# Eight attention tiles' LayerNorm over three engines, w_out later, the end shared out

## Chip, cores and metric

The kernel runs on one Trainium2 chip with eight cores. Each core computes one of the eight sequences of the batch with the same program and the same weights, and sends nothing to the others. The metric is the device time in microseconds of the slowest core.

## What is computed

One decoder layer on a sequence of 2048 tokens of 1024 channels. Four sublayers follow one another, each added to `ALPHA` times its input and normalised:

```
h = LN(a*h + 0.5*swiglu(h, w_ffn1))      # tiles 0..15
h = LN(a*h + mixer(h))                   # tiles 16..31
h = LN(a*h + attention(h, mem))          # tiles 32..47
h = LN(a*h + 0.5*swiglu(h, w_ffn2))      # tiles 48..63
swiglu(h) = (silu(h @ w_in[:, :2816]) * (h @ w_in[:, 2816:])) @ w_out
LN(z) = (z - mean(z)) / sqrt(var(z) + 1e-5) * gain + shift
```

## The kernel before

**Tiles.** A tile is 128 tokens by 1024 channels, numbered `g` from 0 to 63 as above; `n` counts the tiles in the order `SEQ` in which they are normalised. Their float32 sums stand in four buffers, `zt[n % 4]`. The 16 mixer tiles and the first attention tiles overlap in time: the last mixer tiles (28 to 31) are computed between attention tiles 32 to 39, and the first four steps of the last feed-forward part (its "gate" steps) stand between attention tiles too.

**Order of the work.** Nothing is scheduled at run time. Each piece of work is a generator (`ln_norm_dve`, `att_exp_act`, ...) that yields a planned time before each instruction, and `weave` merges the generators of one engine by those times, once, when the program is built. The times come from tables (`LN`, `ATT`, `PACE`) relative to marks such as `t_end(g)`, the planned end of a tile's sum, and `F2`, the planned start of the fifth gate step of the last feed-forward part. Every engine then runs its list strictly in order, and semaphores hold it where an input isn't there. An instruction that waits holds all behind it on its engine; this is so for the queues of SyncE (SP) and GpSimd (POOL) too, which start the transfers.

**LayerNorm of an attention tile.** VectorE adds the sublayer's product from PSUM to the scaled residual in two halves (L689), takes statistics of each half (L729) and joins them to mean and variance (L735). GpSimd makes 1/sqrt(var) in two small instructions (L753, L755). VectorE then makes two passes over 128x1024 float32: subtract the mean and multiply by the gain (L794), multiply by 1/sqrt(var) and add the shift (L799). GpSimd casts the result to bf16 (L812) into one of two buffers `nb`, SP stores the float32 tile (L677) and starts a DMA transpose of the bf16 one (L822) into the 2048-token operand `xt` that the next matmuls read. A cast waits until the transpose of the tile two places earlier has landed.

**Attention on ScalarE.** Per tile it makes four exponentials (L2139), waits for VectorE's reciprocals (L2152), normalises in four instructions (L2160), and, after TensorE's transposes (L581), copies these from PSUM (L2183; tiles 32 to 39). For tiles 40 to 47 a DMA transpose on SP (L2196) does that.

**The last feed-forward part.** The first four gate steps read the transposed tiles 32 to 35; the fifth (at `F2`) is the first to read tiles 36 to 39, so it waits for the transpose of tile 39. The weights `w_in` come through four buffers (L1440), `w_out` in 22 transfers of 256 KB (L1452) that cast float32 to bf16; both are started by GpSimd. `w_out` is first used by sums on VectorE planned 92 us behind `F2`, and by TensorE from about 175 us behind `F2`.

**The end.** The last pair of tiles, 62nd and 63rd in order, is summed from seven products (P1, V1, R1, V2, R2, P2, V3). VectorE does most of the sums from PSUM, GpSimd two sums per pair from SBUF (L1405, L1409), and VectorE normalises: L794 and L799 for the last but one tile, two halves of both passes (L787, L790) for the last.

## Time and profile before

| | |
|---|---|
| Time, median of three runs | 1278.68 us (1277.39 to 1280.91) |
| The profiled execution's own time | 1280.57 us |
| Its span, slowest core (core 0) | 1279.0 us |
| Spans of the eight cores | 1266.5 to 1279.0 us |
| TensorE busy | 1218.8 us (95%) |
| VectorE, ScalarE, GpSimd busy | 870.1, 471.1, 288.2 us |

The span runs from a core's first instruction to its last; the execution's own time adds what lies around it, 1.6 us here. Trace times are counted from the start of the span. An engine that is busy 95% of the span can only be helped in its idle rest, so that what matters is where TensorE stands still, what it waits for there, and how long the work runs on after its last matmul.

### The profile page before, as it was taken

Reading aid. Unit: us, or ns where it says so; the run is one execution under the profiler, and the core shown is the slowest. Engines: PE = TensorE matmul, PEld = TensorE weight load, DVE = VectorE, ACT = ScalarE, POOL = GpSimd, SP = SyncE. Lnnn points to the kernel's source line nnn. Section 1 sums busy time; section 2 is a strip of 40 time slices with the busy share of each in tenths; the row PEclk is TensorE's granted clock in tenths of the full one; section 3 lists DMA queues with packets and bytes.
Section 4 is the critical chain, followed back from the end, with each engine's and each line's share of the span. In section 5 each row is a group of like instructions: output and inputs, shape, how many; then the busy total and the mean of one; then the engine's idle time right before and its main releaser. Section 6 shows DMA issues by size and latency. Waiting matters only on the chain.

```text
span 1279.0 us, 22473 instructions; the slowest of 8 cores (1266.5 to 1279.0 us)
## 1 busy us (share of the span) xinstructions
PE 1218.8 (95%) x6183; PEld 583.8 (46%) x6303; DVE 870.1 (68%) x1352; ACT 471.1 (37%) x981; POOL 288.2 (23%) x475
## 2 busy tenths in 40 slices
PE   5999999999999999999998989899999999999995
PEld 4444445545544444444444444344444444444442
DVE  2876655645565665588787898666676686767786
ACT  1454501145553005635363544322211234444321
POOL 2352220000000102232333442212311242000142
PEclk9999999999999999999999999999999999999998
DMA  8899999598776956344478579999985432555131
GB/s 161 133 142 155 170 209 213 124 165 145 144 142 146 212 136 158 105 125 99 125 183 218 155 181 208 178 178 175 185 142 132 112 119 67 83 91 92 67 132 66
DMA packets 124901, 184.59 MB, mean 144 GB/s; under 512 B 79472, under 2 KB 83568, under 8 KB 122224
## 3 DMA queue, kind: packets, MB, share of 16 engines
q0 software_dynamic: 25920, 89.21, 41.4%
q1 hardware_dynamic: 98576, 92.89, 26.7%
q8 instruction: 59, 0.97, 0.3%
q10 hardware_dynamic: 288, 1.05, 0.3%
q14 instruction: 58, 0.48, 0.1%
HBM read 202.45 MB, written 39.39 MB: 189 GB/s over the span
## 4 chain that ended last, share of the span: by engine, by line
PE 80%; DMA 6%; DVE 5%; issue 5%; ACT 2%; POOL 1%; SPq 0%; DVEq 0%; ACTq 0%; POOLq 0%
PE ps L573 33%; PE ps L1077 26%; PE ps L1206 12%; PE ps L1324 6%; DMA k2s<-arena 3%; DMA arena<-arena 1%; DMA arena<-wf_in 1%; DMA arena<-x 1%; DMA out<-arena 1%; DVE arena L1809 1%; PE ps L581 1%; PE ps L930 1%; DVE arena L799 1%; DVE arena L689 0%; DVE arena L729 0%
## 5 line engine op out<-in xcount | busy, mean ns | idle before, releaser
L573 PE MATMUL ps<-arena 128*128 128x512 bf16 (+2 forms) x2568 | 536.3, 363 | 17.9 <-ACT arena L2183 4.9
L573 PEld LDWEIGHTS ps<-arena 128*128 128x128 bf16 x2624 | 248.1, 98 | 290.0 <-issue 25.4
L1077 PE MATMUL ps<-arena 128*128 128x512 bf16 x1643 | 369.0, 379 | 7.6 <-ACT arena L1110 3.3
L1077 PEld LDWEIGHTS ps<-arena 128*128 128x128 bf16 x1680 | 163.4, 98 | 198.5 <-issue 9.0
L1206 PE MATMUL ps<-arena 128*128 128x512 bf16 x688 | 153.9, 379 | 0.8
L1440 POOL DMA_DIRECT2D arena<-wf_in x87 | 47.1, 542 | 398.7 <-PE ps L1077 241.0
L1324 PE MATMUL ps<-arena 128*128 128x512 bf16 (+1 forms) x616 | 133.3, 375 | 0.9 <-DVE arena L1356 0.3
L794 DVE SCALAR_TENSOR_TENSOR arena<-arena 128x1024 f32<-128x1024 f32 x63 | 80.8, 1282 | 47.4 <-POOL arena L755 47.3
L1206 PEld LDWEIGHTS ps<-arena 128*128 128x128 bf16 x704 | 68.6, 98 | 80.6 <-issue 0.5
L689 DVE SCALAR_TENSOR_TENSOR arena<-arena,ps 128x512 f32<-128x512 f32 x96 | 65.5, 682 | 56.0 <-PE ps L1206 39.8
L1324 PEld LDWEIGHTS ps<-arena 128*128 128x128 bf16 x627 | 61.1, 98 | 72.7 <-issue 1.8
L799 DVE SCALAR_TENSOR_TENSOR arena<-arena 128x1024 f32<-128x1024 f32 x63 | 81.7, 1297 | 2.6 <-DVE arena L794 2.4
L956 ACT ACTIVATE arena<-ps 128x512 f32<-128x512 f32 x44 | 26.3, 597 | 147.5 <-PE ps L573 147.4
L1031 DVE TENSOR_TENSOR arena<-arena 128x512 bf16<-128x512 bf16 x60 | 26.4, 441 | 74.3 <-PE ps L1077 53.6
L729 DVE BATCH_NORM_STATS2 arena<-arena 128x6 f32<-128x512 f32 x98 | 67.7, 691 | 12.3 <-DVE arena L689 10.1
L753 POOL TENSOR_SCALAR arena<-arena 128x1 f32<-128x1 f32 x50 | 16.0, 320 | 210.3 <-DVE arena L735 210.2
L1150 ACT ACTIVATE arena<-ps 128x512 f32<-128x512 f32 x60 | 35.8, 597 | 65.3 <-PE ps L1077 65.3
L1124 ACT ACTIVATE arena<-ps 128x512 f32<-128x512 f32 x60 | 35.8, 597 | 63.4 <-PE ps L1077 59.5
L1168 DVE TENSOR_TENSOR arena<-arena,ps 128x512 f32<-128x512 f32 x60 | 41.2, 686 | 22.9 <-PE ps L1077 22.6
L974 DVE SCALAR_TENSOR_TENSOR arena<-arena,ps 128x512 bf16<-128x512 f32 x56 | 38.5, 687 | 18.3 <-PE ps L573 13.5
L1185 DVE SCALAR_TENSOR_TENSOR arena<-arena 128x512 bf16<-128x512 f32 x60 | 43.0, 717 | 10.6 <-DVE arena L1168 10.2
L1176 DVE SCALAR_TENSOR_TENSOR arena<-arena 128x512 bf16<-128x512 f32 x60 | 41.5, 691 | 12.3 <-ACT arena L1150 11.9
(163 smaller groups left out, 1183.4 us busy)
## 6 DMA issues: line engine op xcount, KB each, us to landing
arena<-wf_in POOLq DMA_DIRECT2D x87, 512.0 KB, 7.5
resid<-arena SPq DMA_DIRECT2D x48, 512.0 KB, 5.2
arena<-resid SPq DMA_DIRECT2D x48, 512.0 KB, 4.3
arena<-wf_out POOLq DMA_DIRECT2D x44, 256.0 KB, 8.0
arena<-x SPq DMA_DIRECT2D x18, 512.0 KB, 7.6
out<-arena SPq DMA_DIRECT2D x15, 512.0 KB, 2.9
arena<-lngb POOLq DMA_DIRECT2D x12, 512.0 KB, 8.2
arena<-wmi POOLq DMA_DIRECT2D x4, 1024.0 KB, 13.3
```

Of the source, the lines that this page charges most:

```text
L573: ins = e.matmul(out, l, r, start=(i == 0), stop=(i == n - 1))
L689: e.scalar_tensor_tensor(zt[n % 4][:, cs], zt[n % 4][:, cs], ALPHA, ps(key), ALU.mult, ALU.add).then_inc(free(key), 1)
L729: e.bn_stats(moments[n % 2][:, 6 * nh:6 * nh + 6], zt[n % 4][:, nh * 512:nh * 512 + 512]).then_inc(sem("ln_mom"), 1)
L794: e.scalar_tensor_tensor(z, z, s[:, 0:1], g_by, ALU.add if n in ACT_STATS else ALU.subtract, ALU.mult).then_inc(sem("ln_cen"), 1)
L799: e.scalar_tensor_tensor(z, z, s[:, 3:4], s_by, ALU.mult, ALU.add).then_inc(sem("ln_out"), 1)
L1077: ins = e.matmul(ps(key), left[:, k, :], right[:, k, :], start=(k == 0 and name in ("sP1", "sP7")), stop=(k == 3), skip_group_check=True)
L1168: e.tensor_tensor(u2(q), u2(q), ps(key), ALU.add).then_inc(free(key), 1)
L1176: e.scalar_tensor_tensor(H[:, hslot(f, DJ[f, half] + q), TG:2 * TG], sg[0], 0.5, u4(q), ALU.mult, ALU.mult).then_inc(sem("s_h1"), 1)
L1185: e.scalar_tensor_tensor(H[:, hslot(f, DJ[f, half] + q), 0:TG], r1(q), 0.5, u2(q), ALU.mult, ALU.mult).then_inc(sem("s_h0"), 1)
L1206: ins = e.matmul(ps(key), H[:, hslot(f, j), t0:t0 + 128], wo[:, j, nh * 512:(nh + 1) * 512], start=(j == 0), stop=(j == JC - 1), skip_grou ...
L1324: ins = e.matmul(out, left[:, sm, :], right[:, m, n0:n1], start=(m == 0 and (name in ("P1", "V1", "R1") or k[0] == "ylast")), stop=(m == 1 ...
L1440: e.dma_start(out=wi[ld % 4].rearrange("p k n -> p (k n)"), in_=wf_in_d[f][ld % JC]).then_inc(sem(f"f{f}_wi{ld % 4}"), 16)
```

## The change

Five edits are made together. TensorE's list of instructions is the same as before.

1. **LayerNorm of tiles 32 to 39.** VectorE still makes the statistics, and then one tiny instruction that negates the mean. ScalarE adds that to the whole tile (centres it), GpSimd multiplies it by the gain, and VectorE makes the second pass alone. The store, cast and transpose are planned about one microsecond later.
2. **w_out.** Its 22 transfers were planned from 28 us before `F2` at 7.2 us from one another, and are now planned from 5 us behind `F2` at 6.2 us.
3. **The end.** The last tile but one is centred by ScalarE, multiplied by the gain on GpSimd in two halves, and passed once by VectorE in two halves. The subtraction of P2 goes through a ScalarE copy with the sign turned and a GpSimd sum. One GpSimd sum (L1409) of the last pair goes to VectorE. The last two tiles are stored in four halves.
4. **The start.** The first two tiles of `x` are each loaded by SP and ScalarE's queue in halves, and not one by each; the loads of the third and fourth wait for both halves.
5. **Residual loads** are planned right behind the store of the tile whose buffer they take.

```diff
+SPLIT = range(32, 40)
+LN_SPLIT = dict(cen=3.3, gain=3.9, nrm=7.8, store=8.9, nb=9.7, tr=10.5)
...
+    if g in SPLIT:
+        return t_end(g) + LN_SPLIT.get(what, LN.get(what))
...
-                at = max(need - 14.0, t_end(SEQ[n - 4]) + 6.3 if n >= 4 else 0.0)
+                at = max(need - 14.0, ln_at(SEQ[n - 4], "store") + 0.05 if n >= 4 else 0.0)
...
-                e.dma_start(out=zt[tt], in_=x_d[tt * 128:(tt + 1) * 128, :]).then_inc(sem(f"x_first{tt}"), 16)
+            for tt in range(2):
+                yield -100.0 + 0.1 * tt
+                e.dma_start(out=zt[tt][:, 0:512], in_=x_d[tt * 128:(tt + 1) * 128, 0:512]).then_inc(sem(f"x_first{tt}"), 16)
+            yield -97.0
+            e.wait_ge(sem("x_first0"), 32)
+            e.dma_start(out=zt[2], in_=x_d[256:384, :]).then_inc(sem("x_first2"), 16)
 
...
+                if n == 62:
+                    for k, (m, c) in enumerate(((62, 0), (63, 0), (63, 1), (62, 1))):
+                        rows = slice((SEQ[m] % 16) * 128, (SEQ[m] % 16) * 128 + 128)
+                        e.wait_ge(sem("ln_out"), 63 + k)
+                        e.dma_start(out=out_d[rows, 512 * c:512 * c + 512], in_=zt[m % 4][:, 512 * c:512 * c + 512]).then_inc(
+                            sem(f"z_store{m % 4}"), 16)
+                    return
...
+                if g in SPLIT:
+                    e.wait_ge(sem("ln_var"), made)
+                    e.tensor_scalar(warm[:, n % 4:n % 4 + 1], stat[n % 4][:, 0:1], -1.0, None, ALU.mult).then_inc(
+                        sem("att_mean"), 1)
+                if n == 62:
+                    e.wait_ge(sem("ln_var"), made)
+                    e.tensor_scalar(zsum[:, 2:3], stat[n % 4][:, 0:1], -1.0, None, ALU.mult).then_inc(sem("last_mean"), 1)
 
...
+        def ln_split_act(e):
+
+            for k, g in enumerate(SPLIT):
+                yield ln_at(g, "cen")
+                n = AT[g]
+                e.wait_ge(sem("att_mean"), k + 1)
+                e.activation(zt[n % 4], zt[n % 4], AF.Identity, bias=warm[:, n % 4:n % 4 + 1]).then_inc(sem("att_cen"), 1)
+
+        def ln_split_pool(e):
+            for k, g in enumerate(SPLIT):
+                yield ln_at(g, "gain")
+                n = AT[g]
+                e.wait_ge(sem("att_cen"), k + 1)
+                e.wait_ge(sem("ln_gain2a"), 16)
+                e.tensor_tensor(zt[n % 4], zt[n % 4], gain2, ALU.mult).then_inc(sem("att_gain"), 1)
...
+        def ln_last_act(e):
+
+            yield ln_at(SEQ[62], "std") + 0.1
+            e.wait_ge(sem("last_mean"), 1)
+            e.activation(zt[62 % 4], zt[62 % 4], AF.Identity, bias=zsum[:, 2:3]).then_inc(sem("last_cen"), 1)
...
+        def ln_last_pool(e):
+            z = zt[62 % 4]
+            for c, at in enumerate((ln_at(SEQ[62], "nrm"), ln_at(63, "std") + 0.1)):
+                yield at
+                cs = slice(512 * c, 512 * c + 512)
+                e.wait_ge(sem("last_cen"), 1)
+                e.wait_ge(sem("ln_gain3"), 16)
+                e.tensor_tensor(z[:, cs], z[:, cs], gain[:, cs], ALU.mult).then_inc(sem("last_gain"), 1)
...
+                if n == 62:
+                    yield ln_at(SEQ[63], "var") + 0.2
+                    e.wait_ge(sem("ln_rstd"), n + 1)
+                    e.wait_ge(sem("last_gain"), 1)
+                    e.wait_ge(sem("ln_shift3"), 16)
+                    e.scalar_tensor_tensor(z[:, 0:512], z[:, 0:512], s[:, 3:4], s_by[:, 0:512], ALU.mult, ALU.add).then_inc(
+                        sem("ln_out"), 1)
+                    continue
+                if g in SPLIT:
+                    yield ln_at(g, "nrm")
+                    e.wait_ge(sem("ln_rstd"), n + 1)
+                    e.wait_ge(sem("att_gain"), g - SPLIT[0] + 1)
+                    e.wait_ge(sem(f"ln_shift{name}"), 16)
+                    e.scalar_tensor_tensor(z, z, s[:, 3:4], s_by, ALU.mult, ALU.add).then_inc(sem("ln_out"), 1)
+                    continue
...
+                    z, s, cs = zt[62 % 4], stat[62 % 4], slice(512, 1024)
+                    e.wait_ge(sem("last_gain"), 2)
+                    e.scalar_tensor_tensor(z[:, cs], z[:, cs], s[:, 3:4], s_by[:, cs], ALU.mult, ALU.add).then_inc(sem("ln_out"), 1)
...
-                yield t_end(g) + LN["tr"]
+                yield ln_at(g, "tr")
...
+            yield t_prod(1, 3, "P2") + PR + 0.1
+            key = ("P2", 1, 3)
+            e.wait_ge(full(key), after(key))
+            e.wait_ge(free(("V1", 1, 3)), after(("V1", 1, 3)))
+            e.activation(sg[0], ps(key), AF.Identity, scale=-1.0).then_inc(sem("p2_neg"), 1)
...
+                    if n == 7:
+                        e.wait_ge(free(k), after(k))
+                        e.tensor_tensor(za[:, 0:512], za[:, 0:512], sg[1], ALU.add).then_inc(sem("z_a0"), 1)
...
+                    if n == 7:
+                        e.wait_ge(sem("p2_neg"), 1)
+                    ins = e.scalar_tensor_tensor(zb[:, 0:512], zb[:, 0:512], ALPHA, ps(k), ALU.mult, ALU.add)
+                    if n < 7:
+                        e.wait_ge(sem("z_b1"), n + 1)
+                        ins = e.tensor_tensor(zb[:, 512:1024], zb[:, 512:1024], ps(k), ALU.subtract)
+                    ins.then_inc(free(k), 1)
...
+                    if (half, p) == (1, 3):
+                        yield t_prod(half, p, "P2") + PR + 0.8
+                        e.wait_ge(sem("z_b1"), 8)
+                        e.wait_ge(free(("V2", half, p)), after(("V2", half, p)))
+                        e.wait_ge(sem("p2_neg"), 1)
+                        e.tensor_tensor(zb[:, 512:1024], zb[:, 512:1024], sg[0], ALU.add).then_inc(sem("p2_added"), 1)
...
-                    yield F2 + (7.2 * j - 28.0 if j < 18 else 7.0 * j - 26.0)
+                    yield F2 + (5.0 + 6.2 * j if j < 18 else 9.0 + 6.0 * j)
```

On ScalarE, around the first of the eight centrings; before, `L2160` is the normalising of attention tile 33's weights, `L2183` the copy of its transposes, `L2139` an exponential of tile 34, `L2078` and `L2024` are the mixer's:

```order
L2160 ACTIVATE arena<-arena 128x256 x2
L2078 ACTIVATE arena<-ps 128x512
L2183 ACTIVATE arena<-ps 128x1024
L2139 ACTIVATE arena<-ps,arena 128x256 x3
L2024 ACTIVATE arena<-ps 128x512
L2139 ACTIVATE arena<-ps,arena 128x256
L2160 ACTIVATE arena<-arena 128x256 x4
```

and in the changed kernel, where `L2243`, `L2266`, `L2222`, `L2161` and `L2107` are these instructions and `L797` is the centring of tile 32:

```order
L2243 ACTIVATE arena<-arena 128x256 x2
L2161 ACTIVATE arena<-ps 128x512
L2266 ACTIVATE arena<-ps 128x1024
L797 ACTIVATE arena<-arena 128x1024
L2222 ACTIVATE arena<-ps,arena 128x256 x3
L2107 ACTIVATE arena<-ps 128x512
L2222 ACTIVATE arena<-ps,arena 128x256
L2243 ACTIVATE arena<-arena 128x256 x4
```

The centring stands behind the copy and ahead of tile 34's exponentials, and nothing else has moved.

On GpSimd, from shortly before `F2` on, before; `L753` and `L755` are the small statistics, `L812` the casts of tiles 38 and 39, `L607` and `L608` load the gain and the shift:

```order
L1452 DMA arena<-wf_out 128x1024
L607 DMA arena<-lngb 128x1024
L608 DMA arena<-lngb 128x1024
L812 CAST arena<-arena 128x1024
L1452 DMA arena<-wf_out 128x1024
L753 TENSOR_SCALAR arena<-arena 128x1
L755 TENSOR_TENSOR arena<-arena 128x1
L812 CAST arena<-arena 128x1024
L1452 DMA arena<-wf_out 128x1024
L753 TENSOR_SCALAR arena<-arena 128x1
L755 TENSOR_TENSOR arena<-arena 128x1
L1452 DMA arena<-wf_out 128x1024
```

and in the changed kernel, where `L805` is the gain of tile 39, `L876` the casts of tiles 38 to 40, `L1523` a load of `w_in` and `L1535` the first of `w_out`:

```order
L876 CAST arena<-arena 128x1024
L768 TENSOR_SCALAR arena<-arena 128x1
L770 TENSOR_TENSOR arena<-arena 128x1
L805 TENSOR_TENSOR arena<-arena 128x1024
L876 CAST arena<-arena 128x1024
L768 TENSOR_SCALAR arena<-arena 128x1
L770 TENSOR_TENSOR arena<-arena 128x1
L876 CAST arena<-arena 128x1024
L1523 DMA arena<-wf_in 128x2048
L768 TENSOR_SCALAR arena<-arena 128x1
L770 TENSOR_TENSOR arena<-arena 128x1
L1535 DMA arena<-wf_out 128x1024
```

The `w_out` transfers of the first piece are gone from here; the first now stands behind a load of `w_in` that waits for the fifth gate step.

On VectorE, at the end; before, from the R2 sum of the last pair (`L1374`), with `L1378` and `L1380` on P2, `L794` the first pass of the last tile but one and `L1392` the sums of V3:

```order
L1374 SCALAR_TENSOR_TENSOR arena<-arena,ps 128x512
L729 BN_STATS arena<-arena 128x6
L735 BN_AGGR arena<-arena 128x2
L1378 SCALAR_TENSOR_TENSOR arena<-arena,ps 128x512
L1380 TENSOR_TENSOR arena<-arena,ps 128x512
L722 BN_STATS arena<-arena 128x6 x2
L794 SCALAR_TENSOR_TENSOR arena<-arena 128x1024
L1392 TENSOR_TENSOR arena<-arena,ps 128x256
L1394 BN_STATS arena<-arena 128x6
L1392 TENSOR_TENSOR arena<-arena,ps 128x256
L1394 BN_STATS arena<-arena 128x6
L735 BN_AGGR arena<-arena 128x2
```

and in the changed kernel, where `L1446` is the sum that GpSimd had and `L750` negates the mean:

```order
L1443 SCALAR_TENSOR_TENSOR arena<-arena,ps 128x512
L1446 TENSOR_TENSOR arena<-arena 128x512
L737 BN_STATS arena<-arena 128x6
L743 BN_AGGR arena<-arena 128x2
L750 TENSOR_SCALAR arena<-arena 128x1
L1452 SCALAR_TENSOR_TENSOR arena<-arena,ps 128x512
L730 BN_STATS arena<-arena 128x6 x2
L1468 TENSOR_TENSOR arena<-arena,ps 128x256
L1470 BN_STATS arena<-arena 128x6
L1468 TENSOR_TENSOR arena<-arena,ps 128x256
L1470 BN_STATS arena<-arena 128x6
L743 BN_AGGR arena<-arena 128x2
```

The pass over 128x1024 and the subtraction of P2 have left the piece between the first and the last join of statistics; a sum of 128x512 and the tiny instruction have come in.

## Rows read from the trace of the kernel before

**Rows 1.** Spans of the cores: the one whose trace is shown.

```profile
core 0: 1279.0 us, clock 0.993
```

**Rows 2.** Core 0, TensorE's waits: total us, times, longest us.

```profile
PE ps L573 <- DMA arena<-arena: 4.8, 3, 3.1
...
PE ps L916 <- DMA arena<-wf_in: 1.6, 1, 1.6
...
PE ps L581 <- ACT arena L2160: 1.3, 1, 1.3
```

**Rows 3.** Core 6, TensorE's waits, the same columns.

```profile
PE ps L573 <- DMA arena<-arena: 9.5, 1, 9.5
```

**Rows 4.** Core 0, TensorE in order of time, 780 to 835 us.

```profile
809.02 3.61 PE L573 MATMUL ps<-arena 128*128 128x512 bf16 x16 [1.09 <-DMA arena<-arena]
815.73 19.55 PE L573 MATMUL ps<-arena 128*128 128x512 bf16 x81 [3.10 <-DMA arena<-arena]
```

**Rows 5.** Core 0, chain of waits: start us, us, what.

```profile
805.45 9.72 DMA arena<-arena
```

**Rows 6.** Core 0, stretches: us, busy by engine, PEclk, DMA share, GB/s.

```profile
800.00:805.00 5.00, 4.95 (x24) 2.29 (x24) 4.11 (x8) 0.56 (x2) 1.63 (x3) 1.00 1.20 212
...
815.00:820.00 5.00, 4.27 (x12) 1.69 (x14) 0.63 (x1) 0.60 (x1) 0.00 (x0) 0.66 1.12 306
```

**Rows 7.** Core 0, transposes of L822 issued from 690 to 785 us.

```profile
DMA to landing us min/median/max: 3.0/4.4/7.0
```

**Rows 8.** Core 0, the transpose of L822 issued at 805.5 us.

```profile
DMA to landing us min/median/max: 9.7/9.7/9.7
```

**Rows 9.** Core 0, GpSimd in order of time, 690 to 860 us.

```profile
785.58 0.63 POOL L1452 DMA_DIRECT2D arena<-wf_out  x1
...
802.15 1.04 POOL L812 CAST arena<-arena 128x1024 bf16<-128x1024 f32 x1 [5.85 <-DMA arena<-arena]
...
810.73 0.53 POOL L1452 DMA_DIRECT2D arena<-wf_out  x1 [0.31 <-issue]
```

**Rows 10.** Core 0, VectorE in order of time, 692 to 832 us.

```profile
716.25 0.21 DVE L735 BATCH_NORM_AGGREGATE arena<-arena 128x2 f32<-128x12 f32 x1 [0.17 <-DVE arena L729]
...
794.98 0.21 DVE L735 BATCH_NORM_AGGREGATE arena<-arena 128x2 f32<-128x12 f32 x1 [0.17 <-DVE arena L729]
...
798.76 1.28 DVE L799 SCALAR_TENSOR_TENSOR arena<-arena 128x1024 f32<-128x1024 f32 x1
```

**Rows 11.** Core 0, ScalarE in order of time, 692 to 832 us.

```profile
715.09 0.47 ACT L2139 ACTIVATE arena<-ps,arena 128x256 bf16<-128x256 f32 x1 [0.56 <-DVE arena L2113]
...
719.51 1.71 ACT L2160 ACTIVATE arena<-arena 128x256 bf16<-128x256 bf16 x4 [0.79 <-DVE arena L2152]
```

**Rows 12.** Core 0, TensorE in order of time, 700 to 740 us.

```profile
722.01 0.61 PE L581 MATMUL ps<-arena 128*128 128x128 bf16 x8
```

**Rows 13.** Core 0, ScalarE's groups by line.

```profile
L774 ACT ACTIVATE arena<-arena 128x1024 bf16<-128x1024 f32 x14 | 16.1, 1149 | 11.9 <-POOL arena L745 11.9
```

**Rows 14.** Core 0, L1405, a GpSimd sum of 128x512 f32.

```profile
L1405 POOL TENSOR_TENSOR arena<-arena x8: 1258/2182/2183, 1001.6 to 1256.7; 128x512 f32<-128x512 f32 x8
```

**Rows 15.** Core 0, L799 from 700 to 800 us.

```profile
L799 DVE SCALAR_TENSOR_TENSOR arena<-arena x12: 1273/1284/1905, 710.6 to 798.8; 128x1024 f32<-128x1024 f32 x12
```

**Rows 16.** Core 0, all engines in order of time, the end.

```profile
1262.42 0.69 DVE L729 BATCH_NORM_STATS2 arena<-arena 128x6 f32<-128x512 f32 x1 [1.58 <-POOL arena L1409]
...
1263.99 0.68 DVE L1380 TENSOR_TENSOR arena<-arena,ps 128x512 f32<-128x512 f32 x1
...
1265.45 1.27 DVE L794 SCALAR_TENSOR_TENSOR arena<-arena 128x1024 f32<-128x1024 f32 x1
...
1268.60 0.26 DVE L735 BATCH_NORM_AGGREGATE arena<-arena 128x2 f32<-128x24 f32 x1 [0.17 <-DVE arena L1394]
...
1270.96 0.75 DVE L787 SCALAR_TENSOR_TENSOR arena<-arena 128x512 f32<-128x512 f32 x1 [0.90 <-POOL arena L755]
...
1273.34 0.75 DVE L790 SCALAR_TENSOR_TENSOR arena<-arena 128x512 f32<-128x512 f32 x1
```

More of the change, by code:

```diff
@@ L796, in ln_norm_dve @@
                 yield ln_at(g, "nrm")
-                e.wait_ge(sem("ln_cen"), n + 1)
+                e.wait_ge(sem("ln_cen"), n + 1 - sum(SEQ[m] in SPLIT for m in range(n)))
                 e.wait_ge(sem(f"ln_shift{name}"), 16)
@@ L1377, in pair_res_dve @@
                     e.wait_ge(full(k), after(k))
-                    e.scalar_tensor_tensor(zb[:, 0:512], zb[:, 0:512], ALPHA, ps(k), ALU.mult, ALU.add)
-                    e.wait_ge(sem("z_b1"), n + 1)
-                    e.tensor_tensor(zb[:, 512:1024], zb[:, 512:1024], ps(k), ALU.subtract).then_inc(free(k), 1)
+                    if n == 7:
[5 more added lines that the diff above has]
+                    ins.then_inc(free(k), 1)
                     k = ("V3", half, p)
@@ L1387, in pair_res_dve @@
                         continue
-                    e.wait_ge(free(("P2", half, p)), after(("P2", half, p)))
+                    e.wait_ge(sem("p2_added"), 1)
                     for c, kc in enumerate((k, ("ylast", 0))):
```

35 lines of the change are left out of this document (14 added, 21 removed).

## The prediction

> **What bounds the kernel now.** TensorE's list is the same before and after, so I look only for time in which TensorE stands still, and for what runs behind its last matmul. First the spans: the trace shown is of the slowest core [rows 1], and its sum is made against that span. Then TensorE's waits. On core 0 the largest that any edit touches is 4.8 us on DMA, in three pieces [rows 2]; on core 6 it is one piece of 9.5 us [rows 3], and the other six cores have it too. In order of time core 0's are a wait of 1.09 us before the matmuls at 809.02 and one of 3.10 us before those at 815.73 [rows 4], the fifth gate step, `F2`. The chain of waits says what ended last there: a transfer from SBUF to SBUF that was issued at 805.45 and took 9.72 us [rows 5], the transpose of tile 39. The wait costs more than itself: in 815 to 820 us the granted clock is 0.66 of full speed [rows 6], between the two levels of 1.2 and 2.4 GHz, which is 0.34 x 5 = 1.7 us of matmul time. It is back at 1.00 in the stretch behind.
>
> Why was the transpose late? Between 690 and 785 us ten transposes of this line landed in 4.4 us at the median and 7.0 at most [rows 7]; this one needed 9.7 [rows 8]. The 16 DMA engines were loaded with 1.20 of their time in 800 to 805 us and 1.12 in 815 to 820 [rows 6]: packets queue. Five `w_out` transfers were issued from 785.58 to 810.73 us, and the cast of tile 39 at 802.15 itself had stood 5.85 us behind an earlier transpose [rows 9], though VectorE had ended the tile's pass at 798.76 + 1.28 = 800.04 [rows 10]. So two transposes in a row, both slow, make tile 39 late.
>
> **w_out moved.** The five transfers leave this stretch; the rest of it (residual loads and stores, transposes, the loads of gain and shift) stays. At the 4.4 us of [rows 7] the tile's chain would be: pass ends 800.0, cast 1.04 us, queue of SP some 2 us, transpose 4.4: 807.6. At the 7.0 us of the same row it is 810.2. TensorE reaches the fifth gate step at 815.73 - 3.10 - 1.09 = 811.5. So the whole of 1.09 + 3.10 + 1.7 = 5.9 us can go. I add what edit 1 does to tile 39: from its statistics at 794.98 + 0.21 [rows 10] the old way took 4.85 us to the end of the pass. The new one takes the negated mean and hand-overs 0.5, centring 1.15 (the nearest row is a ScalarE pass over the same shape, [rows 13]), hand-over 0.15, gain 2 x 1.26 = 2.5 to 2 x 2.18 = 4.4 (twice a GpSimd sum of half the width, smallest and median, [rows 14]), the pass 1.4: 5.7 to 7.6 us, 0.9 to 2.8 us later. The landing is then at 808.5 to 813.0, at worst 1.5 us late. I take 0.9 us of stall and lost clock as left: **-5.0 us**, bounds -5.9 and -2. The later transfers come at 6.2 us and not 7.2, the last 135 us behind `F2`; the first user, planned 92 us behind it, finds its six loaded by 5 + 31 = 36, and the four sums find theirs with over 20 us to spare. This costs nothing while `w_in` stays in time; if not, see the rivals.
>
> **Attention tiles on three engines.** VectorE gives up 8 passes of 1.28 us and takes 8 tiny instructions at about 0.2: 8.6 us less work, but TensorE waits for VectorE there only through short waits, as the 1.3 us behind L2160 [rows 2], so at most 1.3 us of it is gain. Against it stands ScalarE's order. The centring of tile 32 is ahead of tile 34's exponentials and waits for statistics that end at 716.25 + 0.21 [rows 10]. With 0.5 for the mean it runs from 717.0 to 718.1; the exponentials had begun at 715.09 [rows 11]. Three of them, a copy of 0.6 and the fourth then end near 720.5, the normalising begins near 720.9 and not at 719.51, and ends at 722.6. TensorE's transposes, which need it, came at 722.01 [rows 12]: 0.6 to 0.7 us of stall. For tile 33 the centring again comes some 2 us into the exponentials, but VectorE's queue had held the reciprocals longer than that. Over the eight I take **+0.5 us** net, bounds -1.3 and, if every centring came out whole at TensorE, 8 x 1.15 = +9.2.
>
> Queued behind the waiting centring are exponentials, behind these the release of two PSUM banks; behind the gain on GpSimd are the statistics of the next tile, casts, and the `w_in` loads for the first gate steps, which have over 10 us until they are used.
>
> The multiply on GpSimd can hold VectorE up. L799, 1.28 us at the median, once took 1.91 [rows 15], beside a GpSimd pass over two SBUF tensors: 0.63 us lost. Taking that once for each tile, 5 us of VectorE's 8.6 are given back, none of it in the sum. The Trainium skill (SBUF — State Buffer, "SBUF: two separate sides") says that a VectorE instruction with two SBUF inputs and a GpSimd one that reads SBUF hold a shared port pair one at a time, for the whole instruction. By that rule a multiply of 2.5 us could hold VectorE for 2.5 us each time, 20 us in all, and the edit would lose more than it frees; the row's 0.63 agrees with its kind, not with that size, since most of what VectorE does beside the multiply reads PSUM.
>
> **The end.** Before: statistics of half a tile wait 1.58 us for GpSimd (1262.42), the P2 subtraction 0.68, the first pass of the last tile but one 1.27, the join of the last tile's statistics at 1268.60, its first pass at 1270.96, the last one at 1273.34 + 0.75 = 1274.1 [rows 16]. After: the sum that VectorE takes over (0.7 and hand-over) saves 0.6 of the 1.58; 0.68 and 1.27 leave; the tiny mean comes in with 0.3; the join is 0.6 + 0.6 + 1.2 - 0.3, some 1.9 to 2.1 us earlier. The sum on P2 by GpSimd (copy 0.6, sum 1.3 from 1262.1) ends at 1264.1, before VectorE wants it. At the other side one more half pass of 0.75 follows the last tile's, and the second GpSimd half (1.26 and up, [rows 14]) runs beside four VectorE passes over SBUF and may hold them by its own length. So the end is 2.1 - 0.75 = 1.35 us earlier to 0.1 earlier: **-0.8 us**.
>
> **Start and residual loads.** The same bytes go through the same engines; the first matmuls on core 0 waited 1.6 us for `w_in` [rows 2], which no half-load brings forward, and an earlier third tile could push it back. I take **0**, bounds -0.7 and +0.7. The residual loads keep their order but for one swap: 0.
>
> **Sum.** -5.0 + 0.5 - 0.8 = -5.3 us on a span of 1279.0, which is 1273.7. The profiled execution took 1280.57, 1.9 above the median of the three; against the median, 1278.68 - 5.3 = **1273.4 us**.
>
> **Rivals.**
> - *The transpose stays late* (0.18). The gain and shift loads and the transposes themselves may fill the engines without `w_out`, and tile 39 comes up to 2.8 us later. For it: five transfers are a part of the load only. Against: from 690 to 785 us none took over 7.0 us. Half of the 5.9 is then left: 1276.3.
> - *ScalarE becomes the bound between 712 and 800 us* (0.09), the other side. The centring waits for statistics that VectorE delivers late, and the next tile's exponentials, normalising and transposes follow it. Its price is 1.15 us plus the wait, 2.4 to 3.0 us at tiles 32 and 33; at seven tiles 17 us against -6.7 of the rest gives 1289; it decides from about 10.5 us lost there, 1.5 a tile. Against: the normalising mostly has several us before TensorE's transposes, so that I would see one or two tiles pay, not seven. Four paying 2.5 give 1282.
> - *The port takes VectorE's gain back* (0.06): each multiply holds VectorE 2.5 us, the tile sums leave PSUM late and TensorE waits. 8 x (2.5 - 1.1) = 11 us more on a nearly full engine, about half of it at TensorE: 1279.
> - *w_in late behind F2* (0.07). The first `w_out` transfer now stands between two loads of `w_in` that the gate steps behind `F2` need soon, and the spacing is closer. The room is some 4 us; two stalls of 1.5 us and the clock give 1277.
>
> **Numbers.** The forecast has 0.60. Between two measurements of this kernel about 0.3% (3.8 us) can be told from no change, so faster begins at 1274.8. The forecast's own range is 1270 to 1276: core 6's 9.5 us may be the slowest core's in other runs and go whole, and the slowest core's scatter was 3.5 us in three runs. With the rivals the range is 1268.5 to 1279.5. Faster holds most of the forecast's cases and a few of the first rival's: 0.60; same 0.30; slower 0.10.
>
> **What the changed profile would show.** Right: no DMA wait of over 1 us before the fifth gate step and PEclk 1.00 there; tile 39's transpose landing in under 8 us; VectorE some 8 us less busy from 712 to 803 us; one or two new waits of TensorE's transposes on ScalarE of under 1 us each; the last tile's join two us earlier behind TensorE's last matmul, but the last pass only about one. Wrong: new waits of L581's successors on ScalarE at most tiles, a gain multiply near 4.4 us with long VectorE passes beside it, or a `w_in` wait behind `F2`.

## The result: slower by 1%, and the profile after

The changed kernel took 1299.83 us (median of four runs, 1287.47 to 1308.24) against 1279.8 us before: ratio 1.0099, 95% interval 1.0055 to 1.0144. Forecast was 1273.4 us and a ratio of 0.996. In some executions of most kernels, the one before too, cores of one die ran at a lower clock throughout and took from 1300 to over 1500 us; ratios and core figures here leave these out, and with them executions over 1.5% above the fastest of their kernel, such as the changed kernel's 1308.24, in which only single cores were late (1306.7 and 1291.1 us the latest).

The profiled execution took 1299.14 us. First its spans by core, against 1266.5 to 1279.0 us before:

```profile
core 0: 1271.3 us, clock 0.993
core 1: 1273.6 us, clock 0.996
core 2: 1274.0 us, clock 0.994
core 3: 1270.1 us, clock 0.995
core 4: 1269.1 us, clock 0.996
core 5: 1272.9 us, clock 0.995
core 6: 1297.6 us, clock 0.986
core 7: 1271.9 us, clock 0.994
```

Seven cores are about where the forecast put the slowest one (1273.7), and one is 24 us behind them. The metric is the slowest. TensorE's waits on core 6 and, behind them, on core 0 (total us, times, longest):

```profile
PE ps L577 <- DMA arena<-arena: 20.1, 3, 18.4
...
PE ps L577 <- ACT arena L2222: 3.5, 3, 2.3
```

```profile
PE ps L577 <- ACT arena L2266: 4.9, 3, 1.7
PE ps L577 <- ACT arena L2222: 3.5, 3, 2.3
PE ps L577 <- ACT arena L2107: 2.6, 2, 1.4
...
PE ps L577 <- DVE arena L697: 1.6, 1, 1.6
```

Here L577 is a matmul, L2222 an exponential, L2266 the copy of an attention tile's transposes, L2107 an instruction of the mixer and L697 VectorE's sum of a tile. Two things are new against [rows 2, 3]. Every core now waits for the exponentials (L2222, 3.5 us) and for VectorE's tile sum (L697, 1.6 us), and core 6 has a wait of 18.4 us on DMA. The stall before the fifth gate step is gone: core 0 has one wait of 0.55 us there, no core one over 0.95, and the clock that stood at 0.66 in [rows 6] stays full. TensorE in order of time on core 0 and its stretches:

```profile
812.95 22.39 PE L577 MATMUL ps<-arena 128*128 128x512 bf16 x101 [0.55 <-DMA arena<-arena]
```

```profile
800.00:805.00 5.00, 4.95 (x24) 2.27 (x24) 4.48 (x8) 1.70 (x4) 1.04 (x1) 1.00 1.18 233
...
815.00:820.00 5.00, 5.00 (x25) 2.23 (x23) 3.29 (x5) 0.37 (x1) 2.07 (x4) 1.00 1.01 258
```

**The long wait of core 6** ends with the matmuls at 881.20:

```profile
881.20 9.00 PE L577 MATMUL ps<-arena 128*128 128x512 bf16 x29 [18.40 <-DMA arena<-arena]
```

SyncE's queue in order of time on this core (L886 is the transpose of a normalised tile, L2279 that of attention weights), and two stretches of it (PEclk, DMA share and GB/s are the last three columns):

```profile
830.93 1.73 SPq L2279 DMA_TRANSPOSE arena<-arena  x1
...
834.09 13.72 SPq L886 DMA_TRANSPOSE arena<-arena  x1
847.96 10.63 SPq L2279 DMA_TRANSPOSE arena<-arena  x1
...
860.06 22.57 SPq L886 DMA_TRANSPOSE arena<-arena  x1
```

```profile
825.00:830.00 5.00, 4.95 (x24) 2.25 (x23) 1.96 (x4) 3.81 (x13) 2.04 (x3) 1.00 1.56 43
...
875.00:880.00 5.00, 0.00 (x0) 0.00 (x0) 0.00 (x0) 0.00 (x0) 0.00 (x0) 0.50 0.82 136
```

To issue a transpose of L886 takes 1.9 us in the median of core 0's whole run; here single issues take 10.6 to 22.6 us, and the next ones stand behind them. The other seven cores have the same congestion in a mild form: there the L886 issued between 827 and 833 us takes 3.5 to 8.1 us, while in the kernel before those issued between 822 and 836 us took 2.4 to 4.8 on all eight. On core 6 the first stretch that stands out is 825 to 830 us: engines busy with 1.56 of their time move 43 GB/s. Around that time GpSimd issued `w_in` at 820.39, `w_out` at 822.14, `w_in` at 827.40 and `w_out` at 828.91. TensorE then needs a transpose from this queue and stands; the granted clock is 0.60 in 865 to 870 us and 0.50 from there until after the matmuls have begun again.

**The waits near 770 us** are on all cores. ScalarE and then TensorE in order of time, core 0:

```profile
768.19 1.15 ACT L797 ACTIVATE arena<-arena 128x1024 f32<-128x1024 f32 x1 [1.54 <-DVE arena L746]
769.25 0.46 ACT L2222 ACTIVATE arena<-ps,arena 128x256 bf16<-128x256 f32 x1
```

```profile
766.42 1.67 PE L577 MATMUL ps<-arena 128*128 128x512 bf16 x7 [1.43 <-ACT arena L2107]
770.39 5.95 PE L577 MATMUL ps<-arena 128*128 128x512 bf16 x19 [2.31 <-ACT arena L2222]
```

The centring waits 1.54 us for VectorE's negated mean (L746) and runs 1.15 us; the exponentials, and the banks they free, stand behind it. ScalarE waits so for VectorE at seven centrings of eight, and VectorE then for ScalarE, with its reciprocals (L2235). ScalarE's and VectorE's waits, 690 to 830 us:

```profile
ACT arena L797 <- DVE arena L746: 13.7, 7, 4.0
```

```profile
DVE arena L2235 <- ACT arena L2222: 15.3, 10, 3.0
```

Before, the reciprocals waited 4.1 us in this stretch.

To sum both effects I take TensorE's idle time in three stretches: stretch less PE busy, mean of the eight cores' rows. One such row, core 6 after, for the last stretch:

```profile
850.00:1000.00 150.00, 130.97 (x586) 58.79 (x597) 86.44 (x124) 28.08 (x66) 28.31 (x51) 0.93 1.02 156
```

Idle us / PEclk; in the last column mean and, in brackets, the core that idles most:

| kernel | 700 to 780 | 790 to 850 | 850 to 1000 |
|---|---|---|---|
| before | 8.2 / 1.000 | 5.1 / 0.963 | 0.2 (0.7) |
| after | 11.8 / 0.985 | 0.6 / 1.000 | 2.5 (19.0) |

So `w_out`'s move gave 4.5 us of idle time and 0.037 x 60 = 2.2 us of clock on the mean core; the split took 3.6 and 0.015 x 80 = 1.2; one core lost 19. That each part has its own cause rests on the runs of the parts below: e2 (the new plan alone) has 0.6 us in the second stretch, k1 (the split alone) 11.8 us in the first.

**The end.** From TensorE's last matmul to the end of the span it was 14.4 us on every core before and is 13.1 to 13.2 after. VectorE and GpSimd, core 0, in order of time:

```profile
1260.13 0.26 DVE L743 BATCH_NORM_AGGREGATE arena<-arena 128x2 f32<-128x24 f32 x1 [0.17 <-DVE arena L1470]
...
1262.04 1.66 DVE L848 SCALAR_TENSOR_TENSOR arena<-arena 128x512 f32<-128x512 f32 x1 [0.91 <-POOL arena L770]
...
1265.99 0.75 DVE L855 SCALAR_TENSOR_TENSOR arena<-arena 128x512 f32<-128x512 f32 x1
```

```profile
1261.89 1.26 POOL L820 TENSOR_TENSOR arena<-arena 128x512 f32<-128x512 f32 x1
```

The last tile's first half pass (L848) took 1.66 us beside GpSimd's multiplication and 0.74 alone: held for 0.9 of its 1.26 us. The Trainium skill (SBUF — State Buffer, "SBUF: two separate sides") has such a pair take the shared port in turn, whole instruction by whole instruction, the one that starts first ahead; by that L848 would have waited from 1262.04 to 1263.15, 1.1 us, and this row agrees to within 0.2.

### The profile page after: what moved, and what is told of

Same layout as the page of the kernel before. It is cut to its first block, busy times and chain, and to the rows that moved or that the text cites. A ratio compares the mean times of both kernels' runs of the same rounds, so it can differ in the third digit from the quotient of the medians.

```text
span 1297.6 us, 22533 instructions; the slowest of 8 cores (1269.1 to 1297.6 us)
## 1 busy us (share of the span) xinstructions
PE 1220.9 (94%) x6183; PEld 583.3 (45%) x6303; DVE 860.8 (66%) x1353; ACT 480.7 (37%) x991; POOL 307.2 (24%) x485
## 4 chain that ended last, share of the span: by engine, by line
PE 79%; DVE 5%; DMA 5%; issue 5%; ACT 2%; POOL 2%; SPq 1%; DVEq 0%; ACTq 0%; POOLq 0%
PE ps L577 31%; PE ps L1141 28%; PE ps L1270 12%; PE ps L1388 6%; DMA arena<-arena 3%; SPq L886 1%; DMA arena<-wf_in 1%; DMA arena<-x 1%; PE ps L994 1%; DVE arena L697 1%; DVE arena L737 1%; PE ps L585 1%; POOL arena L805 1%; ACT arena L2222 1%; DVE arena L1338 0%
## 5 line engine op out<-in xcount | busy, mean ns | idle before, releaser
L577 PE MATMUL ps<-arena 128*128 128x512 bf16 (+2 forms) x2568 | 539.6, 364 | 38.2 <-DMA arena<-arena 20.1
L577 PEld LDWEIGHTS ps<-arena 128*128 128x128 bf16 x2624 | 248.5, 98 | 313.0 <-issue 50.5
L1523 POOL DMA_DIRECT2D arena<-wf_in x87 | 46.8, 539 | 391.1 <-PE ps L1141 239.5
L697 DVE SCALAR_TENSOR_TENSOR arena<-arena,ps 128x512 f32<-128x512 f32 x96 | 65.4, 682 | 81.2 <-PE ps L1270 40.6
L858 DVE SCALAR_TENSOR_TENSOR arena<-arena 128x1024 f32<-128x1024 f32 x54 | 69.5, 1286 | 44.0 <-POOL arena L770 43.9
L863 DVE SCALAR_TENSOR_TENSOR arena<-arena 128x1024 f32<-128x1024 f32 x54 | 68.9, 1276 | 2.2 <-DVE arena L858 2.2
L1249 DVE SCALAR_TENSOR_TENSOR arena<-arena 128x512 bf16<-128x512 f32 x60 | 43.0, 716 | 10.6 <-DVE arena L1232 10.6
```

Of the source, the lines that this page charges most:

```text
L577: ins = e.matmul(out, l, r, start=(i == 0), stop=(i == n - 1))
L697: e.scalar_tensor_tensor(zt[n % 4][:, cs], zt[n % 4][:, cs], ALPHA, ps(key), ALU.mult, ALU.add).then_inc(free(key), 1)
L858: e.scalar_tensor_tensor(z, z, s[:, 0:1], g_by, ALU.add if n in ACT_STATS else ALU.subtract, ALU.mult).then_inc(sem("ln_cen"), 1)
L863: e.scalar_tensor_tensor(z, z, s[:, 3:4], s_by, ALU.mult, ALU.add).then_inc(sem("ln_out"), 1)
L1249: e.scalar_tensor_tensor(H[:, hslot(f, DJ[f, half] + q), 0:TG], r1(q), 0.5, u2(q), ALU.mult, ALU.mult).then_inc(sem("s_h0"), 1)
L1523: e.dma_start(out=wi[ld % 4].rearrange("p k n -> p (k n)"), in_=wf_in_d[f][ld % JC]).then_inc(sem(f"f{f}_wi{ld % 4}"), 16)
```

## Experiments

Seventeen kernels; x2b is x2 run once more for its profile. T1 was: `w_out` packed behind the fifth gate step makes the long waits of single cores. T2: the split itself costs, in e1 to e4 through the later transposes of tiles 32 to 39, afterwards through ScalarE's order. T3: the start in halves. "Cores" is the median span of all cores over a kernel's executions, "slowest" the median of their slowest core. The kernels ran on five chips, and each ratio is against before on the same chip; before had 1273.7 to 1275.2 and 1278.5 to 1282.2 there. A figure such as "+7.5" is the difference of "cores" to before on the same chip.

| kernel | ratio (95%) | cores | slowest |
|---|---|---|---|
| e1_wout_back | 1.0086 (1.0054–1.0118) | 1281.5 | 1289.3 |
| e2_wout_only | 1.0038 (0.9992–1.0083) | 1270.6 | 1288.4 |
| e3_wout_pace69 | 1.0081 (1.0032–1.0129) | 1278.4 | 1293.6 |
| e4_wout_pace48 | 1.0144 (1.0086–1.0202) | 1281.6 | 1303.3 |
| k1_split_only | 1.0064 (1.0035–1.0092) | 1281.2 | 1286.1 |
| k2_rest_only | 1.0004 (0.9976–1.0032) | 1272.1 | 1279.2 |
| k3_early_three | 1.0044 (1.0009–1.0079) | 1268.2 | 1284.9 |
| e5_after_early_three | 1.0012 (0.9978–1.0046) | 1273.9 | 1278.9 |
| x1_centre_behind_exp | 1.0003 (0.9975–1.0032) | 1278.0 | 1283.0 |
| x2_split_36_39 | 1.0038 (1.0005–1.0072) | 1282.0 | 1286.4 |
| x3_rest_later | 1.0046 (1.0015–1.0077) | 1279.4 | 1285.1 |
| x4_centre_only_later | 1.0084 (1.0049–1.0119) | 1282.6 | 1288.8 |
| c2_five_early | 0.9963 (0.9933–0.9992) | 1271.2 | 1278.4 |
| c3_early3_late12 | **0.9937** (0.9906–0.9968) | 1267.2 | 1274.2 |
| m1_change_mended | 1.0000 (0.9968–1.0031) | 1275.0 | 1279.0 |
| m2_plan_only | 0.9979 (0.9946–1.0012) | 1269.2 | 1276.4 |
| c4_early3_late18 | 0.9983 (0.9949–1.0017) | 1267.2 | 1278.5 |

**Which part?** e1 is the change with the old plan of `w_out`, e2 the kernel before with the new one, e3 and e4 the change at another spacing.

```diff
-yield F2 + (5.0 + 6.2 * j if j < 18 else 9.0 + 6.0 * j)      # the change; e2 adds only this line to before
+yield F2 + (7.2 * j - 28.0 if j < 18 else 7.0 * j - 26.0)    # e1
+yield F2 + 5.0 + 6.9 * j                                     # e3
+yield F2 + 5.0 + 4.8 * j                                     # e4
```

> The changed kernel with the old plan of w_out alone (from 28 us before F2, 7.2 us apart); everything else as changed. Theory T1 (w_out is packed too closely behind F2: with w_in, transposes and residual traffic it loads the DMA engines to their limit, and now and then the queue of transposes grows until TensorE waits 10 to 20 us on one or two cores): the long waits behind F2 are gone, the wait before the fifth gate step is back with 4 to 7 us, median 1274 to 1280, no core over 1288. Rival T2 (the later LayerNorm of tiles 32 to 39 shifts SP's queue so that transposes meet): long waits stay, median 1290 to 1300. Rival T3 (the start in halves brings it about): the same as T2.

> The kernel before with the new plan of w_out alone (from 5 us behind F2, 6.2 us apart). T1: most cores at 1270 to 1274, one or two of each execution 10 to 30 us above, median 1285 to 1300. T2 and T3: no such cores, median 1272 to 1275.

> The changed kernel with w_out from 5 us behind F2 as changed, but 6.9 us apart to the end (the last planned at 150 us behind F2, 5 to 7 us before the sums that need it). T1: fewer and shorter long waits, median 1273 to 1288. T2 and T3: as the changed kernel, 1290 to 1300.

> The changed kernel with w_out 4.8 us apart from 5 us behind F2 (the last at 106 us). T1, as a dose: more cores wait and for longer, median over 1300. T2 and T3: no worse than the changed kernel, 1290 to 1300, since the same transfers are made.

e2: the cores' median falls by 4.0 us and the slowest core's rises by 8: in its profile three cores wait 13.8, 7.8 and 14.3 us between 850 and 875. e4 is worse still. That fits T1, though e4's interval overlaps the change's. Something else stands in e2's profile that T1 does not name: on four further cores TensorE waits 2.2 to 3.4 us for `w_in` near 932 us, the prediction's last rival (with the old plan k2 has such a wait on one core, 3.5 us), and on two of the jammed ones another 4.3 and 5.1 us near 965. In e4 `w_in` comes late on five cores, by 2.5 to 8.1 us. So the packed `w_out` delays two of its neighbours, transposes and `w_in`. e1 no theory expected: the long waits are gone, but with the old plan the ratio is hardly better than the change's (1.0086 against 1.0099), since now all cores are slow (median 1281.5, against 1273.0 for the change). In e3 core 0 still waits 4.7 us for a transpose near 880, and there is another wait, on all cores but one, 3 to 5.5 us near 980: VectorE waits for `w_out`, which at 6.9 us ends 150 us behind the step. "Over 20 us to spare" in the prediction held at 6.2 us only. VectorE on core 5:

```profile
984.03 0.69 DVE L1305 TENSOR_TENSOR arena<-arena 128x1024 bf16<-128x1024 bf16 x1 [9.72 <-DMA arena<-wf_out]
```

**The parts alone.** k1 is the split on the kernel before. k2 is start, residual loads and end without split (`SPLIT = range(0)`, old plan). k3 is before with another plan, e5 the change with a similar one:

```diff
+yield F2 + (7.0 * j - 40.0 if j < 3 else 5.0 + 6.9 * (j - 3))   # k3
+yield F2 + (0.4 * j - 30.0 if j < 3 else 5.0 + 6.8 * (j - 3))   # e5
```

> The kernel before with the split LayerNorm of tiles 32 to 39 alone; w_out, start, end and residual loads as before. Theory T2 (the split itself costs TensorE time, because ScalarE's centring passes push the four exponentials of the next tile back): the waits of matmuls for the exponentials (3.5 us) and for VectorE's half sum (1.6 us) that every core showed after the change come back here, the 1.3 us wait for ScalarE's normalising goes, the granted clock falls once near 770 us (about 1.6 us), and the stall before the fifth gate step stays at 4 to 5 us: +4 to +6 us, ratio 1.003 to 1.005. Rival (what made the version with the old w_out plan slow was the start or the end): 0.999 to 1.001.

> The changed kernel with the split LayerNorm switched off (no tile in it) and the old w_out plan: start in halves, residual loads and the shared-out end stay. Theory T2 (the split is what costs): the end gives back its 0.8 us and nothing else moves, -0.5 to -1.5 us, ratio 0.999 to 1.000. Rival (start or end cost): 1.003 to 1.006.

> The kernel before, with only w_out's plan changed: three transfers at 40, 33 and 26 us ahead of the fifth gate step, none between there and 5 us behind it, then 6.9 us apart (last at 129 us behind it). Theory T1 (what hurts is only a w_out transfer next to the transpose of tile 39, and w_out packed closer than before behind the fifth step): the stall of 4 to 5 us goes on all cores, the spacing behind it is nearly that of before (7.2 us), so few cores get long waits: -3 us, ratio 0.997 to 0.998, at most one core in ten above 1285 us. Rival (any of w_out displaced behind the fifth step makes the queue of transposes late, whatever the spacing): as with the moved plan alone, 1.002 to 1.006, one core in five above 1285 us.

> The changed kernel with three w_out transfers put where its DMA engines stood idle, 30 us ahead of the fifth gate step, and the other nineteen 6.8 us apart from 5 us behind it. T1 with T2: the long waits behind the fifth step become rare, the split's 4 to 6 us stay, and the gone stall gives 4 to 5 us back: ratio 0.999 to 1.003. Rival (w_out behind the fifth step hurts whatever its spacing): 1.006 to 1.010 as the changed kernel.

k1 settles e1: the split alone adds 7.5 us to the median core. T2's mechanism stands, its sum was short, because the stall at the fifth step also grew. In k1 and the x kernels L2170 is the exponential, L693 the sum of a tile, L798 GpSimd's multiplication and L811 VectorE's second pass. k1's first two stretches on core 0, and TensorE there:

```profile
700.00:780.00 80.00, 67.61 (x398) 33.11 (x404) 57.68 (x96) 45.40 (x128) 42.62 (x45) 0.98 0.68 169
790.00:850.00 60.00, 52.97 (x233) 23.42 (x236) 37.19 (x56) 19.24 (x57) 18.09 (x25) 0.94 0.92 184
```

```profile
772.45 7.85 PE L577 MATMUL ps<-arena 128*128 128x512 bf16 x28 [2.30 <-ACT arena L2170]
...
805.42 4.75 PE L577 MATMUL ps<-arena 128*128 128x512 bf16 x11 [4.82 <-DMA arena<-arena]
...
823.61 6.63 PE L577 MATMUL ps<-arena 128*128 128x512 bf16 x30 [2.00 <-DMA arena<-arena]
```

A second wait like the last of these, 1.85 us or more, stands on six of eight cores; before, the longest beside the main one was 1.1 on core 0. Means of the cores: idle 11.8 / clock 0.988 and 6.7 / 0.929, which is 3.6 + 1.0 + 1.6 + 2.0 = 8.2 us over before. k2 excludes T3, the residual loads and the end as causes of a loss of this size; its profile has the end's gain of 1.25 us (13.2 us behind the last matmul), which is less than the ratio's interval can show. In k3 the median core is 5.5 us faster, T1's gain, but one core in fourteen is above 1285 us and the ratio is the rival's. Its profiled core 0 repeats core 6 of the change:

```profile
849.34 18.26 SPq L822 DMA_TRANSPOSE arena<-arena  x1
```

e5 came out as T1 with T2 had it: the split's waits stay in 700 to 780 us (11.7 us idle in the mean), the stall at the fifth step shrinks to 2.2, and the one makes up for the other.

**Why the split costs.** All on k1 (old plan). x1 moves centring and all that follows, x3 all but the centring and multiplication, x4 only these; the residual loads stand behind the stores, which moves no instruction in k1. x2 splits four tiles.

```diff
-LN_SPLIT = dict(cen=3.3, gain=3.9, nrm=7.8, store=8.9, nb=9.7, tr=10.5)
+LN_SPLIT = dict(cen=5.9, gain=6.5, nrm=9.4, store=10.5, nb=11.3, tr=12.1)   # x1
+LN_SPLIT = dict(cen=3.3, gain=3.9, nrm=9.4, store=10.5, nb=11.3, tr=12.1)   # x3
+LN_SPLIT = dict(cen=5.9, gain=6.5, nrm=7.8, store=8.9, nb=9.7, tr=10.5)     # x4
+SPLIT = range(36, 40)                                                       # x2, x2b
```

> The split LayerNorm alone on the kernel before, w_out as before, but ScalarE's centring is planned behind the next tile's four exponentials, not ahead of them (what follows it moves 1.6 us later; the residual loads stand behind the stores, as in the change). Theory T2 (the centring ahead of the exponentials holds TensorE, 3.5 us of waits and the clock's dip near 770 us): these waits are gone, while the transpose of tile 39 ends later and the stall before the fifth gate step grows from 4.8 to 6 or 7 us; sum +5 to +7 us, ratio 1.004 to 1.006. Rival (only the later end of the LayerNorm costs, the waits for the exponentials are an exchange for waits that would come anyway): 1.008 or more.

> As the split alone, but only for tiles 36 to 39; tiles 32 to 35 keep the two VectorE passes. T2: the waits for the exponentials and for VectorE near 750 and 770 us and the dip of the clock there are gone (5 us), the longer stalls before and behind the fifth gate step (4 to 5 us and 2 to 3 us) stay: +2 to +4 us, ratio 1.002 to 1.003. Rival (the cost lies wholly in tiles 36 to 39): 1.006 as with all eight tiles.

> The split alone with the centring where the change has it (ahead of the exponentials), and VectorE's second pass, store, cast and transpose planned 1.6 us later. T2 (ScalarE waits for the mean with the exponentials behind it): the cost stays, ratio 1.005 to 1.008, matmuls wait again for the exponentials near 770 us. Rival (VectorE's second pass stood too early and held the sums behind it): 1.000 to 1.002.

> The split alone with only the centring and GpSimd's multiplication planned 2.6 us later, behind the four exponentials; VectorE's second pass, store, cast and transpose as in the change. T2: most of the cost goes, as with everything later: ratio 0.999 to 1.003. Rival (the place of VectorE's second pass decides; here it waits 2.6 us longer for GpSimd than in the change): 1.006 to 1.010.

> The split for tiles 36 to 39 alone, once more for its profile. Theory T2: no wait of 2 us for the exponentials near 770 us and no dip of the clock there, but a longer stall before the fifth gate step than the kernel before has (4 us or more on most cores, with the clock's fall behind it). Rival: its loss is spread over small waits of TensorE at each of the four tiles.

x1 leaves 2.9 of the 7.5 us, and its ratio shows no loss: no wait for exponentials, clock 1.000 in 700 to 780 us, and the stall at the fifth step does not grow as I had expected (4.2 us idle, 0.978). x3 leaves 4.9 us over before: with the centring ahead of the exponentials TensorE still waits 2.4 to 3.8 us for them (3.5 in k1). But x4 gains nothing on k1 (8.1 us over before), against T2: there VectorE's second pass stands where it stood and waits for GpSimd. VectorE's waits, 690 to 830 us, in x4 and then in k1:

```profile
DVE arena L811 <- POOL arena L798: 14.0, 5, 3.4
```

```profile
DVE arena L811 <- POOL arena L798: 1.7, 2, 1.1
```

So both orders count: on each of the two engines the split instruction must stand where its input is ready. x1 is not free of loss either. VectorE's second pass still waits for GpSimd there, and the sums behind it make TensorE wait, 3.5 to 3.7 us on every core (1.6 in k1, 4.8 to 5.8 in x4, 0.3 to 0.5 before). x1, core 0, 690 to 830 us:

```profile
DVE arena L811 <- POOL arena L798: 9.3, 4, 2.8
...
PE ps L577 <- DVE arena L693: 3.5, 5, 0.9
```

No run has a plan in which neither engine waits. x2 costs 6.9 us on the median core, as much as all eight tiles: against T2 its profile (x2b, one run, 1291.25 us) shows the wait for the exponentials near 770 us. It follows the centring of tile 37 (766.95 us, after 1.6 us of waiting for the mean), so that I had put it down to the wrong tiles; tiles 32 to 35 add the wait for VectorE's sum near 750 and 0.6 us to the median core. TensorE on core 2:

```profile
769.15 1.34 PE L577 MATMUL ps<-arena 128*128 128x512 bf16 x4 [2.37 <-ACT arena L2170]
...
801.51 8.81 PE L577 MATMUL ps<-arena 128*128 128x512 bf16 x26 [4.17 <-DMA arena<-arena]
```

**Where w_out belongs.** c2, c3, c4 are k2 with other plans; m2 is before with c3's plan; m1 is the whole change with x1's numbers and c3's plan.

```diff
+yield F2 + (4.0 * j - 40.0 if j < 5 else 20.0 + 6.8 * (j - 5))    # c2
+yield F2 + (7.0 * j - 40.0 if j < 3 else 12.0 + 6.7 * (j - 3))    # c3, m1, m2
+yield F2 + (7.0 * j - 40.0 if j < 3 else 18.0 + 6.4 * (j - 3))    # c4
```

> Start, residual loads and end of the change, no split, and w_out in another plan: five transfers from 40 us ahead of the fifth gate step at 4 us, none from there to 20 us behind it, then 6.8 us apart (last at 129 us). T1 (w_in, w_out and transposes that meet just behind the fifth step start the long waits): no stall at the fifth step, few cores with long waits, -3 to -5 us, ratio 0.996 to 0.998. Rival (the five early ones delay the transposes of tiles 36 to 39): a stall of 3 us or more before the fifth step, ratio 1.000 or more.

> Start, residual loads and end of the change, no split, and w_out with three transfers at 40, 33 and 26 us ahead of the fifth gate step, the rest from 12 us behind it, 6.7 us apart (last at 133 us). T1: as with the five early ones, ratio 0.996 to 0.998, fewer than one core in twenty above 1285 us. Rival (any w_out closer than 7 us apart behind the fifth step starts long waits in some cores): one core in ten or more above 1285 us, ratio 1.001 to 1.005.

> The whole change with two numbers mended: centring and what follows planned behind the exponentials, and w_out with three transfers at 40, 33 and 26 us ahead of the fifth gate step and the rest from 12 us behind it, 6.7 us apart. T1 with T2: both costs gone, the stall before the fifth step gone too; no better than the version without the split, since VectorE's time bounds nothing there: ratio 0.994 to 0.997. Rival (the split still makes the transposes late and fills GpSimd's queue): 0.998 to 1.003.

> The kernel before with w_out's plan alone: three transfers at 40, 33 and 26 us ahead of the fifth gate step, the rest from 12 us behind it, 6.7 us apart; no other edit. T1: this plan alone brings nearly all of what it brought together with start and end (0.9937): ratio 0.994 to 0.997, cores' median 5 to 7 us below before. Rival (the later start at 12 us doesn't matter, the run before had luck or gained by start and end): 1.000 to 1.005 as with the plan that started at 5 us.

> As the version with three early w_out transfers and start and end of the change, but the other nineteen begin 18 us behind the fifth gate step and stand 6.4 us apart (last at 133 us). If the start decides: ratio 0.992 to 0.995, hardly a core above 1280 us. If the spacing decides: long waits between 840 and 880 us in one core of ten, ratio 0.997 to 1.002.

c3 is the fastest, 0.6% below before. In its profile all eight cores idle under 1 us in 790 to 850, and seven 0.3 in the mean behind; core 1 still has one long wait:

```profile
867.52 12.82 PE L577 MATMUL ps<-arena 128*128 128x512 bf16 x47 [13.37 <-DMA arena<-arena]
```

The share of cores above 1285 us is 7% in k3 (start at 5 us) and 1 to 2% in c3, m2 and c4 (12 and 18 us); before has 1 to 6%, by chip. c3 and m2 do better than k3 although their spacing is closer (6.7 against 6.9 us), which speaks for the start and against the spacing, though k3's and m2's intervals still touch; but c4, which starts later still, gained nothing more: `w_in` comes late near 935 us on one core (4.44 us). Neither of c4's two expectations was met, and c3 against c4 is two intervals that meet. In m2 the cores' median falls by 5.3 us, but the interval touches 1; what start and end add to it is some 2 us in the cores' median (k2 against before, c3 against m2), of which the profile shows 1.25 at the end. In c2 five early transfers bring back stalls of 2.1 to 5.7 us at the fifth step on four cores. m1 was to show both costs gone (0.994 to 0.997) and came out where its rival had it: as fast as before, and 0.6% slower than c3, the same without the split. Its cores still idle 11.0 us in 700 to 780 and 3.9 us in 790 to 850, against 8.1 and 0.2 in c3. The first is x1's remainder. The second is the later transposes, which bring back the stall that the plan had removed. So x1's numbers do not mend the split; e5, with the split's old numbers and a similar plan, has 1.0012 (0.9978 to 1.0046), which can't be told from m1.

## The prediction, step by step

**What bounds the kernel**: right. The stall before the fifth step was DMA load on tile 39's transpose, and without `w_out` there it goes on every core, clock included (m2: 0.1 us idle, clock 1.000).

**w_out moved, -5.0 us**: right in kind for what leaves (4.5 us idle and 2.2 of clock on the mean core after the change, above the bound of 5.9, which was core 0's). Alone it takes 4.0 us from the median core (e2), but not from the slowest. Wrong was the sentence "This costs nothing while w_in stays in time". It failed in the step that priced the new place by its users alone, and only by when they need `w_out`. What got in the way are the transposes of SyncE's queue, which share the DMA engines: 7.8 to 18.4 us on one to three cores of eight (after, e2), and so the slowest core rises by 8 us (e2). I had read for the old place that packets queue at a share of 1.1 to 1.2 and did not ask the same of the new place. The rival nearest to it, `w_in` late, had 0.07 and two stalls of 1.5 us; it shows in e2 (2.2 to 3.4 us on four cores) and not in the profile of the change, and the wait that decides was for a transpose, up to 18 us. The bounds of this term had no loss in them.

**Split, +0.5 us**: the failing step beside it, measured at +7.5 (k1). Of the 8.2 us that k1's two stretches show, 3.6 lie at the fifth gate step, where the change has no stall; inside the change the split costs 3.6 + 1.2 = 4.8 us in 700 to 780 (the table above), still far from 0.5. Its upper bound of 9.2 held. The arithmetic for tile 32 was of the right kind; that it was then carried over "the eight" from the two tiles that I had followed was the error. The loss lies at tile 37, where the centring waits 1.5 us for its mean with the exponentials behind it, at one tile sum near 750 us, and at the transposes of the last tiles, the clock's falls with them. The rival "ScalarE becomes the bound" had the right mechanism at 0.09, but as a loss at four to seven tiles of ScalarE alone; what came out at TensorE are three waits for exponentials, 3.5 us together (2.3 the longest), one of 1.6 us for VectorE, the clock and, in k1, the later transposes.

**GpSimd's multiplication**: taken as 2.5 to 4.4 us, it was 2.34 to 2.37 at all eight tiles. The port rival was not put to the test there: none of VectorE's passes over two SBUF tensors ran beside a multiplication (cores 0, 2 and 6), and its second passes took 1.27 to 1.29 us. At the end one did meet, as shown above. The prediction's "once took 1.91" was short by one: before, two second passes on core 0, of 1.85 and 1.91 us, ran beside a GpSimd sum of 1.04 us. In all three meetings VectorE was held 0.2 us less than the two instructions overlap: 0.57 of 0.78, 0.63 of 0.83 and 0.92 of 1.11 us.

**The end, -0.8 us**: 1.25, within its bounds; the join of the last tile came 2.0 us earlier behind the last matmul and the last pass 0.9, as forecast. **Start and residual loads, 0**: no cost or gain that a run could tell.

**The median and the range**: even with every term right, the time follows the slowest core, and the range was built from terms that are the same on all cores; it had no term for single cores that are late by themselves. It took the scatter of three runs of before, 3.5 us, for the scatter after, which was 21 us in four.

## What to carry to other kernels

When a transfer is moved, price its new neighbours as carefully as its old ones: look at who shares the DMA engines there, and at the queue that issues transposes above all. In a kernel timed by its slowest core a plan that gains 4 us on the median core and jams one to three cores of eight loses; compare the distribution over cores, not one trace. A pass handed to another in-order engine costs nothing only if its input is ready when it comes up there; check this at each tile and on both sides of the hand-over. Here moving one side alone gained nothing or a part, moving both left 2.9 of 7.5 us, and no run made the hand-over free. A cost found alone and a gain found alone need not add up: the better plan for `w_out` removes a stall that the split's later transposes bring back (m1).

## Not expected of the hardware

- A transpose that SyncE issues in 1.9 us in the median took 10.6 to 22.6 us to issue on core 6, where the DMA share was 1.25 in the mean of 834 to 882 us, and held the whole queue for that time.
- DMA engines busy with 1.56 of their time moved 43 GB/s, while a stretch at 1.01 moved 258: the share does not tell the throughput. Why a jam lasts 50 us on one core, while seven that run the same program pass with one issue of 3.5 to 8.1 us, stays open.
- A VectorE pass over 128x512 took 1.66 us beside a GpSimd multiplication and 0.74 alone; in this and two other meetings it was held for 0.2 us less than the two overlap.
